# Moving the matmul operand buffers to other offsets within 512 bytes

## The diff under test

It replaces the four 64-byte spacers by others and puts 192 bytes (48 float32) in front of `h` and `cmp`. In the views of `h` and `cmp` that hold the high input of the two mixers, the first of the eight tiles starts at the front of that space, 192 bytes ahead of where it would follow from the others. The three slots of the inner tiles in `pt` are no longer adjacent: the third starts 320 bytes later. By the sizes in the code the starts of the buffers, counted in bytes past a multiple of 512, are:

| buffer | before | after |
|---|---|---|
| ring, high (the weights) | 128 | 128 |
| h, cmp: tiles 1 to 7 of the mixers' high input | 192 | 320 |
| h, cmp: tile 0 of the mixers' high input | 192 | 128 |
| u, eb | 192 | 320 |
| pt, ac, xp (ap) | 448 (448) | 320 (320) |
| pt: third inner slot | 448 | 128 |
| xc, z, qr, kv | 192 | 320 |

The last hunks, which make the same replacements of `[:, f % 3]` by `[f % 3]` for the second block, are left out.

```diff
--- before.py
+++ after.py
@@ -292,25 +292,41 @@
         return a.rearrange("p (n t) -> p n t", n=n)
     m.ring, m.low = typed_twice("ring", RING * 1024)
     m.high = sb("high", HIGH * 1024, F32R)
-    half_line = lambda k: sb(f"half_line{k}", 16)
-    half_line(0)
-    h, hparts = typed_twice("h", ND * S)
-    m.h, m.uhi = tiles(h[:], ND), tiles(hparts[:], ND)
+    def room(name, n):
+
+        sb(name, n)
+
+    class Placed:
+
+
+        def __init__(self, *tiles):
+            self.tiles = tiles
+
+        def __getitem__(self, key):
+            return self.tiles[key[1]]
+    AHEAD = 48
+
+    def first_tile_ahead(parts):
+        return Placed(parts[:, 0:S], *[parts[:, AHEAD + k * S:AHEAD + (k + 1) * S] for k in range(1, ND)])
+    h, hparts = typed_twice("h", AHEAD + ND * S)
+    m.h, m.uhi = tiles(h[:, AHEAD:AHEAD + ND * S], ND), first_tile_ahead(hparts)
     u, ulo = typed_twice("u", ND * S)
     m.u, m.ulo = tiles(u[:], ND), tiles(ulo[:], ND)
     eb = sb("eb", 2048)
-    cmp_, cmp_parts = typed_twice("cmp", 2048)
+    room("past_eb", 80)
+    cmp_whole, cmp_whole_parts = typed_twice("cmp", AHEAD + 2048)
+    cmp_, cmp_parts = cmp_whole[:, AHEAD:AHEAD + 2048], cmp_whole_parts[:, AHEAD:AHEAD + 2048]
     m.par2 = sb("par2", DEPTH * PAR2["all"])
     m.rs_h = sb("rs_h", S)
     m.entry = sb("entry", 96)
     m.ln_last = sb("ln_last", 16)
-    half_line(1)
+    room("past_ln_last", 80)
     pt, ptr = typed_twice("pt", 4096)
     ap_ = sb("ap", ND * (S + TAPS_A - 1))
-    half_line(2)
+    room("past_ap", 16)
     ac, acr = typed_twice("ac", ND * S)
     xp, xp_parts = typed_twice("xp", NXB * (S + TAPS_B - 1))
-    half_line(3)
+    room("past_xp", 80)
     xc, xc_parts = typed_twice("xc", NXB * S)
     z = sb("z", ND * S)
     qr, qr_parts = typed_twice("qr", ND * S)
@@ -344,8 +360,9 @@
     m.uhi_ffn = tiles(acr[:], ND)
     m.sq = tiles(eb[:], ND)
     m.silu = tiles(pt[:, 0:768], 3)
-    m.hid, m.hidlo = tiles(pt[:, 768:1536], 3), tiles(ptr[:, 768:1536], 3)
-    m.hidhi = tiles(ptr[:, 1536:2304], 3)
+    slots = lambda a, places: [a[:, at:at + S] for at in places]
+    HID, HIDHI = (768, 1024, 1360), (1664, 1920, 2256)
+    m.hid, m.hidlo, m.hidhi = slots(pt, HID), slots(ptr, HID), slots(ptr, HIDHI)
     m.apad = tiles(ap_[:], ND)
     m.merged = tiles(ap_[:, 0:ND * S], ND)
     m.oT_hi, m.oT_lo = tiles(xp_parts[:, 0:2048], ND), tiles(qr_parts[:], ND)
@@ -424,7 +441,7 @@
     m.qkm = xc[:, 2048:2816].rearrange("p (b t) -> p b t", b=2)
     m.mm2 = pt[:, 768:2304].rearrange("p (h t) -> p h t", h=4)
     m.mx = small[:, 8:16].rearrange("p (b r) -> p b r", b=2)
-    m.uhi2 = tiles(cmp_parts[:], ND)
+    m.uhi2 = first_tile_ahead(cmp_whole_parts)
     m.ps = ctx.enter_context(nc.psum_tensor("ps", [P, 8, 512], F32))
     return m
 
@@ -599,8 +616,8 @@
                 t.wait_ge(sem["lo_g"], at("lo_g", q * (NF + FRONT) + fk + 1))
                 t.wait_ge(sem["hidlo"], at("hidlo", q * NF + fk + 1))
                 for n in range(ND):
-                    x = product3(mm, ps[:, n // 2, (n % 2) * S:(n % 2 + 1) * S], m, i, n, m.hidhi[:, f % 3],
-                                 m.hidlo[:, f % 3], start=False, stop=last, skip_group_check=True)
+                    x = product3(mm, ps[:, n // 2, (n % 2) * S:(n % 2 + 1) * S], m, i, n, m.hidhi[f % 3],
+                                 m.hidlo[f % 3], start=False, stop=last, skip_group_check=True)
                     if last and n in (1, 3, 5):
                         x.then_inc(sem["pairs"], 1)
                 x.then_inc(done, 1)
@@ -1104,7 +1121,7 @@
 
             def hidden_high(f, fk):
                 a.wait_ge(sem["hid"], at("hid", q * NF + fk + 1))
-                act(m.hidhi[:, f % 3], m.hid[:, f % 3], ACT.Copy).then_inc(sem["hidhi"], 1)
+                act(m.hidhi[f % 3], m.hid[f % 3], ACT.Copy).then_inc(sem["hidhi"], 1)
 
             def step(i, f, fk, rounds=0):
                 silu(i, f, rounds)
@@ -1517,11 +1534,11 @@
             def hidden(f, fk):
                 v.wait_ge(sem["silu"], at("silu", q * NF + fk + 1))
                 b = 6 if isinstance(fk, int) and fk == 0 else 4 + f % 3
-                tt(m.hid[:, f % 3], ps[:, b, S:2 * S], m.silu[:, f % 3], ALU.mult).then_inc(sem["hid"], 1)
+                tt(m.hid[f % 3], ps[:, b, S:2 * S], m.silu[:, f % 3], ALU.mult).then_inc(sem["hid"], 1)
 
             def hidden_low(f, fk):
                 v.wait_ge(sem["hidhi"], at("hidhi", q * NF + fk + 1))
-                tt(m.hidlo[:, f % 3], m.hid[:, f % 3], m.hidhi[:, f % 3], ALU.subtract)\
+                tt(m.hidlo[f % 3], m.hid[f % 3], m.hidhi[f % 3], ALU.subtract)\
                     .then_inc(sem["hidlo"], 1)
 
             low(cb + 3, HIGHS * q + 4)
...
```

More of the change, by code:

```diff
@@ L2860, in hidden @@
             v.wait_ge(sem["relu"], at("relu", fk + 1))
-            tt(m.hid[:, f % 3], m.silu[:, f % 3], m.silu[:, f % 3], ALU.mult).then_inc(sem["hid"], 1)
+            tt(m.hid[f % 3], m.silu[:, f % 3], m.silu[:, f % 3], ALU.mult).then_inc(sem["hid"], 1)
         def hidden_low(f, fk):
             v.wait_ge(sem["hidhi"], at("hidhi", fk + 1))
-            tt(m.hidlo[:, f % 3], m.hid[:, f % 3], m.hidhi[:, f % 3], ALU.subtract)\
+            tt(m.hidlo[f % 3], m.hid[f % 3], m.hidhi[f % 3], ALU.subtract)\
                 .then_inc(sem["hidlo"], 1)
```

## What the kernel has to compute

```python
def swiglu_ffn(u, w_gate, w_up, w_down):
    return (jax.nn.silu(u @ w_gate) * (u @ w_up)) @ w_down
...
        u = modulate(h, mod[:, 0, 0], mod[:, 0, 1])
        y = swiglu_ffn(u, ffn_w_gate[l, 0], ffn_w_up[l, 0], ffn_w_down[l, 0])
        h = layer_norm(DN_ALPHA * h + MACARON_WEIGHT * mod[:, 0, 2] * y, ln_g[l, 0], ln_b[l, 0])
        u = modulate(h, mod[:, 1, 0], mod[:, 1, 1])
        y = hybrid_token_mixer(u, w_in[l], ...)
```

```python
    h = rmsnorm(x, norm_mix)
    z = h @ w_in
    ...
    x = x + mixed @ w_out

    u = jax.nn.relu(rmsnorm(x, norm_ffn) @ w_ff1)
    return x + (u * u) @ w_ff2
```

## Baseline

| | |
|---|---|
| time, median of 3 runs | 2650.83 us (2647.97 to 2651.24) |
| the profiled execution's own time | 2644.98 us |
| its span | 2642.9 us |
| its granted TensorE clock, mean | 0.989 of full speed |
| TensorE matmul busy | 2535.6 us (96%), 19834 matmuls |
| VectorE / ScalarE / GpSimd busy | 1854.6 (70%) / 1249.0 (47%) / 1000.1 us (38%) |
| chain that ended last | PE 82%, DVE 9%, ACT 3%, POOL 3%, DVE queue 2%, issue 1% |
| of it the three lines of `product3` (L457, L458, L459) | 21%, 20%, 20% |
| DMA | 481.31 MB, mean 182 GB/s |

### Its profile

The page is one execution under the profiler, slowest core; times in us unless marked ns, Lnnn a source line. Parts: engine busy times, 40 slices in busy tenths (PEclk is TensorE's granted clock), DMA queues, the critical chain, the costliest instruction groups (busy, mean ns, idle before and its releaser), DMA issues.

```text
span 2642.9 us, 51832 instructions
## 1 busy us (share of the span) xinstructions
PE 2535.6 (96%) x19834; PEld 2395.2 (91%) x19834; DVE 1854.6 (70%) x2870; ACT 1249.0 (47%) x2067; POOL 1000.1 (38%) x588
## 2 busy tenths in 40 slices
PE   3999999999999999999999999999998999998999
PEld 3999999888889989989998878999988999988999
DVE  6775899566685686669985766775856676766676
ACT  2444456245554454444542555444554444554444
POOL 2433987200033233369860000333640344640344
PEclk9999999899999999999999999999999999999999
DMA  8775874333477678767642325775433556534564
GB/s 332 254 270 178 275 229 143 104 99 109 138 268 241 181 244 272 239 221 234 197 135 87 99 97 204 261 243 152 152 112 121 158 184 187 151 118 124 156 186 132
DMA packets 131493, 481.31 MB, mean 182 GB/s; under 512 B 14848, under 2 KB 14848, under 8 KB 130560
## 3 DMA queue, kind: packets, MB, share of 16 engines
q1 hardware_dynamic: 107280, 389.12, 46.8%
q0 software_dynamic: 23040, 83.90, 8.8%
q10 hardware_dynamic: 1008, 6.00, 0.6%
HBM read 475.82 MB, written 3.15 MB: 181 GB/s over the span
## 4 chain that ended last, share of the span: by engine, by line
PE 82%; DVE 9%; ACT 3%; POOL 3%; DVEq 2%; issue 1%; DMA 0%; SPq 0%; ACTq 0%; POOLq 0%
PE ps L457 21%; PE ps L459 20%; PE ps L458 20%; PE ps L709 4%; PE ps L563 2%; DVE ps L1659 2%; POOL eb L2034 1%; POOL ring_parts L1982 1%; PE ps L511 1%; PE ps L939 1%; PE ps L468 1%; DVE eb L1400 1%; PE ps L471 1%; PE ps L469 1%; DVE ring_parts L1452 1%
## 5 line engine op out<-in xcount | busy, mean ns | idle before, releaser
L458 PE MATMUL ps<-u_parts,high 128*128 128x256 f32 x3808 | 1064.7, 280 | 0.0
L458 PEld LDWEIGHTS ps<-u_parts,high 128*128 128x128 f32 x3808 | 717.2, 188 | 0.4
L1073 ACT ACTIVATE high<-ring 128x1024 fp32r<-128x1024 f32 x461 | 485.6, 1056 | 387.9 <-PE ps L459 352.7
L457 PE MATMUL ps<-ac_parts,high 128*128 128x256 f32 x1952 | 546.8, 280 | 10.5 <-DVE ring_parts L1452 7.0
L459 PE MATMUL ps<-ac_parts,ring_parts 128*128 128x256 f32 x1952 | 544.7, 279 | 0.0
L1987 POOL TENSOR_TENSOR ring_parts<-ring,high 128x1024 fp32r<-128x1024 f32 x88 | 225.9, 2567 | 466.1 <-ACT high L1073 466.1
L457 PE MATMUL ps<-h_parts,high 128*128 128x256 f32 x1328 | 378.7, 285 | 7.0 <-POOL ring_parts L1982 5.5
L457 PEld LDWEIGHTS ps<-ac_parts,high 128*128 128x128 f32 x1952 | 366.5, 188 | 13.1 <-DVE ring_parts L1452 9.1
L459 PE MATMUL ps<-h_parts,ring_parts 128*128 128x256 f32 x1328 | 372.2, 280 | 0.0
L1982 POOL TENSOR_TENSOR ring_parts<-ring,high 128x1024 fp32r<-128x1024 f32 x138 | 332.0, 2416 | 94.1 <-ACT high L1073 92.8
L459 PEld LDWEIGHTS ps<-ac_parts,ring_parts 128*128 128x128 f32 x1952 | 366.1, 188 | 0.0
(11 more groups left out here) (475 smaller groups left out, 5044.1 us busy)
## 6 DMA issues: line engine op xcount, KB each, us to landing
ring<-stream_dram SPq DMA_DIRECT2D x736, 512.0 KB, 3.6
xc<-ada_dram POOLq DMA_DIRECT2D x84, 512.0 KB, 5.7
z<-ada_dram POOLq DMA_DIRECT2D x36, 512.0 KB, 6.7
qr<-ada_dram POOLq DMA_DIRECT2D x36, 512.0 KB, 6.1
h_aside<-ac ACTq DMA_DIRECT2D x2, 1024.0 KB, 4.0
eb<-ada_dram POOLq DMA_DIRECT2D x4, 512.0 KB, 5.1
h<-h_aside ACTq DMA_DIRECT2D x2, 1024.0 KB, 6.2
conb<-con_dram ACTq DMA_DIRECT2D x1, 1032.0 KB, 7.7
```

The costliest lines, as they stand in the source:

```text
L457: mm(out, hi, xh, start=start, stop=False, **kw)
L458: mm(out, hi, xl, start=False, stop=False, **kw)
L1073: act(high_of(m, i), chunk_of(m, i), ACT.Copy).then_inc(made, 1)
```

## Expected

The prediction took TensorE's matmul spacing to bound the kernel. From 2650.8 us it subtracted 43.7 us for the triples on ac and pt, with the mixers unchanged, giving 2607 us, range 2568 to 2656.

## Measured

New time over old: 0.9874, so faster.

The kernel after takes 2617.47 us (median of 4 runs, 2612.36 to 2620.64), the kernel before beside it 2651.03 us (4 runs, 2647.97 to 2651.91): 33.6 us less, a ratio of 0.9874 with a 95% interval of 0.9856 to 0.9891. Both programs have the same 51832 instructions.

A forecast was written before the change was run, and what follows sets the result against it.

The forecast's parts named there:

- TensorE's spacing bounds the kernel and address changes act through it: Whole kernel: TensorE has 82% of the span and in long stretches never idles, so moved addresses count through matmul spacing.
- The gain is in the feed-forward nets, the mixers stay: Triples on ac and pt gain 4.6 ns on each of 9504 matmuls; the mixers' 5568 matmuls stay as they are.
- 192 is a fast place, 448 a slow one, one tile at 448 slows the triple: Moving tiles: feed-forward triples with a tile at 448 take 117.0 ns a matmul, mixer triples at 192 take 112.4.
- The supposition that 320 costs what 192 costs: Moving tiles put at 320 past a multiple of 512 were assumed as fast as at 192, giving 43.7 us.
- The exceptions: Tiles at 128 touch one triple in eight of the mixers and a third of the inner products; no row prices them.
- 4.6 ns on 9504 matmuls, 43.7 us: Triples on ac and pt: 3 x (1952 + 1216) matmuls each gain 4.6 ns, nearly all on the path.
- The way to the other side: 320 behaves like 448: feed-forward stays, mixers lose 4.6 ns on 5568 matmuls, 25.6 us, ending at 2676 us; slower 0.17.

## Afterwards

### Why the prediction was right in direction and range and wrong in its reason

The main cause of the measured 33.6 us: each product is a triple of matmuls, and the stream of triples has two paces, 340 and 353 ns a triple (113.3 and 117.8 ns a matmul). In the kernel before, 238 of the 244 chunks of eight triples on `ac`, most of them for the input of the feed-forward nets, ran at the long pace; in the kernel after, 19 did. It does so because its moving tiles lie 192 bytes from the weights modulo 512, where the short pace can hold, and because in the feed-forward nets every third slot of the inner tiles, at distance 0 from the weights, brings the stream back to it. Moving the weights alone by 128 bytes took the whole gain back (2650.77 us); moving weights and tiles together kept it (2612.46 us); with all tiles at distance 192 and none at distance 0 the kernel took 2628.03 us. The granted clock is not the cause: it was lower after (0.983 to 0.986) than in most runs before.

Point by point:

- **TensorE's spacing bounds the kernel and address changes act through it: right.** Its busy time fell from 2535.6 to 2506.6 us with the same 19834 matmuls, and no other engine's changed by more than 1.2 us.
- **The gain is in the feed-forward nets, the mixers stay: right in the totals, wrong in the spacing.** The pair of nets between the two mixers went from 416 to 407 us, the second layer's mixer from 484 to 487. But the mixers' triples did get shorter, on `h` from 349.8 to 343.8 ns and on `cmp` from 350.4 to 343.2, and that gain did not reach the total.
- **"192 is a fast place, 448 a slow one, one tile at 448 slows the triple": wrong.** This is the step that failed. It rested on one stretch of the mixer, 30.00 us with 267 matmuls. Twenty microseconds later, with the same buffers at the same places, the kernel before has 214 matmuls in 25.00 us, 116.8 ns each, which is as slow as the feed-forward net. Its mixer had both paces and changed between them at halts; the stretch had caught the short one. With all moving tiles of the kernel before at 192 it took 2644.96 us (ratio 0.9989, 0.9971 to 1.0008), nothing like the 2607 that the step promised.
- **The supposition that 320 costs what 192 costs came true by luck.** Nothing ahead of the result gave a reason for it, and by place it is not so: with tiles at 192 the time was 2644.96 us when they lay 64 bytes from the weights and 2612.46 us when they lay 192 from them. The change happened to put them at the good distance.
- **The exceptions (the mixers' first tile and the third inner slot, at the weights' own 128) are small change: wrong.** They were said to touch few products and to have no price. A triple on the third slot costs 360 ns, 20 more than the short pace, on a third of 1216 triples, about 8 us; and yet with the third slot put back beside the others the kernel took 2631.84 us (ratio 0.9941, against 0.9874 for the kernel after). Where it stands, the long pace does not last past the next third inner chunk: three times in the trace of the kernel after, such a chunk ended it with no halt, and in the trace without the exceptions no chunk did.
- **4.6 ns on 9504 matmuls, 43.7 us: too much, for 33.6.** The triples on `ac` fell by 11.6 ns and those on `pt`, where the third slot costs more, by 7.2 (3.9 and 2.4 ns a matmul instead of 4.6): 1952 x 11.6 + 1216 x 7.2 = 31 us. The mixers' triples, forecast to stay, fell by 6.0 and 7.2 ns, 12 us by their counts. That these 43 us come so near the forecast's 43.7 is chance. The spans of the two traces differ by 24.3 us only (2642.9 and 2618.6), so some 19 us were given back. In one part of the first mixer the granted clock was 0.83 instead of 0.88 and 55 us became 59. Over the whole traces the missing share of the clock is 0.011 of 2642.9 us and 0.017 of 2618.6, 29 and 45 us, so the clock can account for up to 16 of the 19. The rest of the runs bears this out: the copy of the kernel after with everything moved by 384 bytes took 2606.75 and 2606.98 us at a mean clock of 0.987 and 0.988, and 2621.78 and 2617.94 at 0.982 and 0.983. The kernel before ran mostly at 0.985 to 0.989. That the quicker stream brings the lower clock about is argued from this and not shown.
- **The way to the other side, 320 behaving like 448 (2676 us): did not come.** It treated the place in SBUF as the cause again.

The Trainium skill, in "TensorE: Matmul & The Clock Gate", section "Step-by-step: what each phase is for", says that TensorE has two independent SBUF read ports, so that loading the next weights takes no read bandwidth from the running matmul. This case's runs differ from that in their numbers: with the weights alone moved by 128 bytes the kernel took 2650.77 us and not 2617, which speaks against two wholly independent reads in this stream, and the measurement decides. The same page's section "Back-to-back issue gap" has 262 cycles for an isolated gap at 256 columns, from which an estimate is 109 ns at 2.4 GHz, and says that in a stream of weight loads and matmuls both set the spacing. The traces here, one weight load to each matmul at a granted clock of 1.00, have 113.3 and 117.8 ns, 4 and 8% above that estimate.

What stays open: the circuit behind it; whether the period is 512 or 256 bytes, since the two distances at which the long pace prevails, 64 and 320, differ by 256; which tile of a triple has to keep the distance; why a halt sometimes changes the pace and sometimes does not; and whether the exceptions must lie at a distance of exactly 0. Another distance was tried only with the rest moved too: with the weights alone moved the exceptions lay at 128 and the rest at 320, so that run does not part the two, and the return to 2650.77 us exceeds the some 16 us that the exceptions are worth.

### What to carry to other kernels

Where TensorE is the bound and each matmul loads its weights, measure the spacing of starts over the whole trace and as a distribution: a mean over one stretch can hide that a stream has two paces, and one stretch can show the wrong one. Try layouts by the distance of the moving tiles from the weights (modulo 512 bytes; 192 was the good one here) rather than by their own alignment, and when a layout shows both paces, try whether one tile in the cycle at another distance keeps the stream in the short one. Such a tile must be tried together with the layout it is for: here tiles at distance 0 gained about 16 us with the rest at 192 bytes (ratio 0.9874 with them, 0.9933 without) and lost 0.28% with the rest at 64 and 320.

### What the runs showed of the hardware

- At a granted clock of 1.00, triples of one shape ran at 340 or at 353 ns for tens of microseconds, with the change at a halt: after a wait of 0.30 us at 280.62 in the kernel before, and after a run of one-column matmuls at 105.40 in the kernel with all tiles at distance 192. Without a halt it changed only at a tile at another distance than the rest.
- The distance between moving tile and weights, taken modulo 512 bytes, decides which pace prevails: with all tiles at 192, 88 of 244 chunks on `ac` had the short pace or one near it; at 320 with `u` at 64, 6 of 244; with all at 64, 1 of 244, in the slowest of ten executions. A triple wholly at 0 takes 360 ns, and the next ones return to 340 if their distance is 192, but not if it is 320 or 64.
- DMA and VectorE traffic did not set the pace in the stretches read: the mixer's stretch with VectorE busy for 28.85 of 30.00 us and a DMA share of 0.85 had the short pace, and the output product of the second block in the same trace, from 2430 to 2435 us with VectorE busy for 2.40 of 5.00 us and a DMA share of 0.55, the long one.
- Two kernels whose traces mix both paces had the widest spreads: 2640.0 to 2661.25 us over 24 runs of the kernel before, 2625.08 to 2644.63 over 9 with all tiles at distance 192. Where almost only the long pace was seen, with tiles at distance 0 added to the old places, 10 runs lie between 2653.64 and 2659.65. That the paces cause the spread is not shown; the granted clock varied with it, from 0.983 to 0.992 in the kernel before.
